# A mixture of experts whose last two blocks reach their tokens by one-hot products, with the gate applied per block

**Trace summary.** How to read it: one execution, slowest core, us unless ns; L and a number is a source line. 1 busy time by engine, 2 the same in 40 slices (tenths; PEclk the granted TensorE clock), 3 DMA queues, 4 the chain that set the end, 5 groups by cost and what they waited for, 6 DMA issues and landing times. The chain is left out here.

```text
span 1986.5 us, 23958 instructions
## 1 busy us (share of the span) xinstructions
PE 1915.9 (96%) x8842; PEld 1557.1 (78%) x8842; DVE 1364.7 (69%) x1452; ACT 897.0 (45%) x995; POOL 502.4 (25%) x260
## 2 busy tenths in 40 slices
PE   7999899999999999999999999999999999999993
PEld 6877787888888878778887787877887887888772
DVE  5438757666676669544055564767999988999895
ACT  3225334322323451232003224136888887887883
POOL 3520014000000005526563644600222211322220
PEclk9999999999999999999999999999999999999997
DMA  5311203656553222223332221234999999999994
GB/s 177 113 64 43 56 22 105 206 176 201 201 170 106 96 93 85 85 106 106 94 97 64 85 85 64 89 138 175 371 369 375 365 367 364 377 384 367 360 363 166
DMA packets 109626, 364.29 MB, mean 183 GB/s; under 512 B 21311, under 2 KB 23662, under 8 KB 83054
## 3 DMA queue, kind: packets, MB, share of 16 engines
q1 hardware_dynamic: 94272, 333.62, 46.8%
q10 hardware_dynamic: 10382, 25.42, 4.0%
q0 software_dynamic: 4896, 4.21, 0.6%
HBM read 353.49 MB, written 23.34 MB: 190 GB/s over the span
## 5 line engine op out<-in xcount | busy, mean ns | idle before, releaser
L3089 DVE TENSOR_TENSOR m_lo<-m_raw,m_hi 128x2048 fp32r<-128x2048 f32 x200 | 449.2, 2285 | 7.5 <-ACT m_hi L3015 7.1
L3015 ACT ACTIVATE m_hi<-m_raw 128x2048 fp32r<-128x2048 f32 x200 | 382.7, 1921 | 102.9 <-DMA m_raw<-in_w_exp_gate_dram 66.8
L264 PE MATMUL ps<-xhi,whi 128*128 128x512 f32 x936 | 374.1, 400 | 7.2 <-DVE xlo L493 3.4
L266 PE MATMUL ps<-xhi,wlo 128*128 128x512 f32 x936 | 366.0, 391 | 0.0
L265 PE MATMUL ps<-xlo,whi 128*128 128x512 f32 x936 | 365.7, 391 | 0.0
L241 POOL TENSOR_SCALAR whi<-raw 128x2048 fp32r<-128x2048 f32 (+1 forms) x55 | 105.2, 1912 | 828.1 <-PE ps L266 722.1
L243 POOL TENSOR_TENSOR wlo<-raw,whi 128x2048 fp32r<-128x2048 f32 (+1 forms) x55 | 255.0, 4637 | 4.6
L264 PE MATMUL ps<-m_hi,xt_hi 128*128 128x512 f32 x544 | 217.2, 399 | 9.0 <-DVE xt_lo L3094 7.5
L264 PEld LDWEIGHTS ps<-xhi,whi 128*128 128x128 f32 x936 | 176.5, 189 | 48.4 <-issue 9.2
L265 PE MATMUL ps<-m_lo,xt_hi 128*128 128x512 f32 x544 | 214.0, 393 | 0.0
L266 PE MATMUL ps<-m_hi,xt_lo 128*128 128x512 f32 x544 | 213.1, 392 | 0.0
(11 more groups left out here) (497 smaller groups left out, 2992.0 us busy)
## 6 DMA issues: line engine op xcount, KB each, us to landing
m_raw<-in_w_exp_gate_dram SPq DMA_DIRECT2D x68, 1024.0 KB, 6.8
m_raw<-in_w_exp_up_dram SPq DMA_DIRECT2D x68, 1024.0 KB, 6.8
m_raw<-in_w_exp_down_dram SPq DMA_DIRECT2D x68, 1024.0 KB, 6.8
raw<-in_w_in_dram SPq DMA_DIRECT2D x42, 1024.0 KB, 5.2
ada_w<-in_w_ada_dram ACTq DMA_DIRECT2D x48, 512.0 KB, 4.3
raw<-in_w_up_dram SPq DMA_DIRECT2D x16, 1024.0 KB, 5.5
raw<-in_w_down_dram SPq DMA_DIRECT2D x16, 1024.0 KB, 5.1
raw<-in_w_o_dram SPq DMA_DIRECT2D x4, 1024.0 KB, 5.2
```

The lines of the kernel that those rows point to most:

```text
L264: nc.tensor.matmul(o, lh, rh, start=start, stop=False)
L266: return nc.tensor.matmul(o, ll, rh, start=False, stop=stop)
L3015: nc.scalar.activation(m_hi[s][:], m_raw[s][:], ACT.Copy).then_inc(m_split, 1)
L3089: nc.vector.tensor_tensor(m_lo[s][:], m_raw[s][:], m_hi[s][:].bitcast(F32), ALU.subtract).then_inc(m_low, 1)
```

**Timings so far.**

| | us |
|---|---|
| three runs, median | 1981.45 |
| the profiled execution, its own time | 1988.31 |
| its span in the trace | 1986.5 |
| TensorE busy | 1915.9 (96%) |
| VectorE busy | 1364.7 (69%) |
| ScalarE busy | 897.0 (45%) |
| GpSimd busy | 502.4 (25%) |

**Computes.**

```python
def hierarchical_moe(h, ...):          # h: (512, 1024)
    weights, expert = ...              # two experts and weights a token
    # the 1024 (token, expert) pairs sorted by expert, each expert's rows
    # padded to blocks of 128 rows; row_token, block_e: tables of that order
    def expert_block(args):
        xb, e = args
        return jnp.dot(jax.nn.silu(jnp.dot(xb, w1[e])) * jnp.dot(xb, w3[e]), w2[e])
    y_pad = lax.map(expert_block, (h_pad, block_e)).reshape(P, D)
    y_assign = y_pad[dest_of_flat].reshape(T, TOP_K, D)
    return jnp.sum(y_assign * weights[:, :, None], axis=1)
# behind it, per token: x = x + gate * mixture ; out = rmsnorm(x, norm_final)
```

**Patch.** GpSimd multiplies each block's rows by the gate's row before it stores them. The last two blocks are not stored: their rows are split and multiplied on TensorE by a one-hot matrix that takes each to its token. DRAM rows that get no store must read as zeros, so SyncE writes zeros over `y_rows` ahead. The pairs of rows are loaded two stores earlier and added on GpSimd. `y_free` is now signalled by GpSimd's product and not by the landing of the store. The products that only spread a column over rows become transposes, in an earlier stage too.

```diff
@@ -936,7 +937,7 @@
                 for t in range(TT):
-                    last = nc.tensor.matmul(ps[:, 1, t * P:t * P + P], tok_root[:, t:t + 1].to_broadcast([P, P]), ident, start=True, stop=True)
+                    last = nc.tensor.transpose(ps[:, 1, t * P:t * P + P], tok_root[:, t:t + 1].to_broadcast([P, P]), ident)
                 last.then_inc(row_full, 1)
@@ -1062,14 +1063,14 @@
                     for h in range(GH):
-                        last = nc.tensor.matmul(heads(c)[:, h], step[:, c, h:h + 1].to_broadcast([P, P]), tri, start=True, stop=True)
+                        last = nc.tensor.transpose(heads(c)[:, h], g_col[:, 0, c, h:h + 1].to_broadcast([P, P]), ident)
                     last.then_inc(rows_pe, 1)
 
                 def betas(c):
                     if c >= 2:
                         pe.wait_ge(kb_dve, c - 1)
                     for h in range(GH):
-                        last = nc.tensor.matmul(heads(4 + c % 2)[:, h], beta[:, c, h:h + 1].to_broadcast([P, P]), ident, start=True, stop=True)
+                        last = nc.tensor.transpose(heads(4 + c % 2)[:, h], beta[:, c, h:h + 1].to_broadcast([P, P]), ident)
                     last.then_inc(beta_pe, 1)
@@ -1111,9 +1112,9 @@
                         nc.tensor.matmul(step_sum, tri, step[:].rearrange("p t h -> p (t h)"), start=True, stop=True).then_inc(cols_pe, 1)
-                        rows(0)
                     else:
                         pe.wait_ge(cols_dve, 1)
+                        rows(0)
                         rows(1)
@@ -2189,6 +2190,9 @@
                     load_expert(sp, e, c, s)
+                sp.wait_ge(xs_pad, 1)
+                for i in range(2 * TT):
+                    sp.dma_start(y_rows[i * P:i * P + P, :].rearrange("p (k n) -> p k n", n=P), xs[:, :, 2 * T:MAIN_PAD]).then_inc(y_blank, 16)
                 sp.wait_ge(xs_done, 1)
@@ -2859,11 +2863,22 @@
         fin_t = place("fin_t", o_raw + K2 * TT * D, [P, TT, D])
-        g_row = place("g_row", o_raw + K2 * TT * D + TT * D, [P, 2, D])
-        
+        g_row = place("g_row", o_raw + K2 * TT * D + TT * D, [P, D])
+        gate_row = place("gate_row", o_yhi + 2 * D, [P, D])
+        y_sent = place("y_sent", o_ylo + 3 * D, [P, D])
+        w_last = place("w_last", o_yhi + 3 * D, [P, 2])
+        r_last = place("r_last", o_yhi + 3 * D + 8, [P, 2])
+        hot_one = place("hot_one", o_yhi + D, [P, T])
+        to_token = place("to_token", o_yhi, [P, 2, T], F32R)
+        y_end = place("y_end", o_ylo, [P, D])
+        end_hi = place("end_hi", o_ylo + D, [P, 2, D], F32R)
+        end_lo = place("end_lo", o_h, [P, 2, D], F32R)
+        end_gate, end_h, end_l, hot_made, end_full, pair_sum, pair_add = (sem(n) for n in (
+            "end_gate", "end_h", "end_l", "hot_made", "end_full", "pair_sum", "pair_add"))
         got = [sem(f"got{t}") for t in range(TT)]
         gain_in, g_full, fin_sq, fin_rstd, out_done = (sem(n) for n in ("gain_in", "g_full", "fin_sq", "fin_rstd", "out_done"))
-        fin = Steps(sem("fin"), "sum", "gate", "add")
+        fin = Steps(sem("fin"), "add")
+        last_w = sem("last_w")
         fin_out, fin_inv = sem("fin_out"), sem("fin_inv")
@@ -2908,10 +2923,12 @@
                     load(final, DOWN_C + i, n, i - 2)
-                sp.wait_ge(m_used, seen(n, -3))
-                sp.dma_start(g_row[:, 1, :], IN["norm_final_2"].unsqueeze(0).partition_broadcast(P)).then_inc(gain_in, 16)
-                sp.wait_ge(y_stored, n * 16)
+                sp.wait_ge(m_used, seen(n, -5))
+                sp.dma_start(g_row[:], IN["norm_final_2"].unsqueeze(0).partition_broadcast(P)).then_inc(gain_in, 16)
+                sp.wait_ge(y_stored, n * 16 - 32)
                 for t in range(TT):
+                    if t == 2:
+                        sp.wait_ge(m_used, seen(n, -3))
                     sp.dma_start(y_got[:, t], y_rows.rearrange("(k t p) d -> t p k d", k=K2, p=P)[t]).then_inc(got[t], 16)
@@ -2924,20 +2941,26 @@
                     pool.wait_ge(y_made, b + 2)
+                    nc.gpsimd.tensor_tensor(y_sent[:], y_out[:], gate_row[:], ALU.mult).then_inc(y_free, 1)
+                    pool.wait_ge(y_free, b + 2)
                     nc.gpsimd.tensor_tensor(p_col[:, 2:3], p_col[:, 0:1], p_col[:, 1:2], ALU.add)
-                    nc.gpsimd.indirect_dma_start(y_rows, bass.IndirectOffsetOnAxis(ap=row_at[:, 0:1], axis=0), y_out[:], None,
+                    nc.gpsimd.indirect_dma_start(y_rows, bass.IndirectOffsetOnAxis(ap=row_at[:, 0:1], axis=0), y_sent[:], None,
                                                  bounds_check=K2 * T - 1, oob_is_err=False).then_inc(y_stored, 16)
                     pool.wait_ge(y_stored, b * 16 + 16)
-                    nc.gpsimd.tensor_tensor(p_col[:, 3:4], p_col[:, 0:1], p_col[:, 1:2], ALU.add).then_inc(y_free, 1)
+                    nc.gpsimd.tensor_tensor(p_col[:, 3:4], p_col[:, 0:1], p_col[:, 1:2], ALU.add)
 
                 pool.wait_ge(tab_made, 1)
-                with pool.Fori(0, NE - 1) as b:
+                pool.wait_ge(g_full, 2)
+                pool.wait_ge(y_blank, 16 * 2 * TT)
+                with pool.Fori(0, NE - 2) as b:
                     rows_stored(b)
                 n = blocks_count(pool)
                 with pool.Fori(NE, BLOCKS) as b:
                     with pool.If(b < n):
-                        rows_stored(b - 1)
-                rows_stored(n - 1)
+                        rows_stored(b - 2)
+                for t in range(TT):
+                    pool.wait_ge(got[t], 16)
+                    nc.gpsimd.tensor_tensor(y_got[:, t, 0, :], y_got[:, t, 0, :], y_got[:, t, 1, :], ALU.add).then_inc(pair_sum, 1)
 
@@ -2984,6 +3007,9 @@
                 last.then_inc(tab_full, 1)
+                for k in range(KT):
+                    last = nc.tensor.transpose(ps[:, LB + k // 4, k % 4 * P:k % 4 * P + P], mod[:, 40 + k:41 + k].to_broadcast([P, P]), ident)
+                last.then_inc(g_full, 1)
                 with pe.Fori(1, NE) as b:
@@ -2992,6 +3018,7 @@
                 pe.wait_ge(ht_l, n)
+                pe.wait_ge(g_full, 2)
                 product(n, -2, (LB, LB + 1), ht_hi, ht_lo, 0)
@@ -3001,11 +3028,25 @@
                     last.then_inc(half_full, 1)
-                for k in range(KT):
-
-                    last = nc.tensor.matmul(ps[:, k // 4, k % 4 * P:k % 4 * P + P], mod[:, 40 + k:41 + k].to_broadcast([P, P]), ident,
-                                            start=True, stop=True)
-                last.then_inc(g_full, 1)
+
+                def to_tokens(t, i):
+                    for j in range(2):
+                        for src in (end_hi, end_lo):
+                            last = nc.tensor.matmul(ps[:, 2 * t + j, :], to_token[:, i, t * P:t * P + P], src[:, i, j * T:j * T + T],
+                                                    start=i == 0 and src is end_hi, stop=i == 1 and src is end_lo)
+                    if i == 1:
+                        last.then_inc(end_full, 1)
+
+                pe.wait_ge(hot_made, 2)
+                pe.wait_ge(end_l, 1)
+                for t in range(TT - 1):
+                    to_tokens(t, 0)
+                pe.wait_ge(end_gate, 3)
+                to_tokens(TT - 1, 0)
+                pe.wait_ge(hot_made, 4)
+                pe.wait_ge(end_l, 3)
+                for t in range(TT):
+                    to_tokens(t, 1)
 
@@ -3053,6 +3094,8 @@
                 round_of(1, -3)
+                act.wait_ge(g_full, 1)
+                nc.scalar.activation(gate_row[:], ps[:, LB:LB + 2, :].rearrange("p b n -> p (b n)"), ACT.Copy).then_inc(g_full, 1)
                 act.wait_ge(tab_made, 1)
@@ -3064,14 +3107,15 @@
                 rows_out(n - 2, seen(n - 1, 3))
-                act.wait_ge(y_free, n)
+                nc.scalar.activation(r_last[:], ridx_f[:, bass.ds(n - 2, 2)], ACT.Copy).then_inc(last_w, 1)
+                nc.scalar.activation(w_last[:], w_slot[:, bass.ds(n - 2, 2)], ACT.Copy).then_inc(last_w, 1)
+                act.wait_ge(end_gate, 1)
+                nc.scalar.activation(end_hi[:, 0], y_out[:], ACT.Copy).then_inc(end_h, 1)
+                nc.scalar.activation(fin_s[:, 1, 0:1], eps_col, ACT.Sqrt)
                 for j in range(2):
-                    act.wait_ge(half_full, j + 1)
-                    ins = nc.scalar.activation(y_out[:, j * T:j * T + T], ps[:, LB + j, :], ACT.Identity, scale=w_slot[:, bass.ds(n - 1, 1)])
-                ins.then_inc(y_made, 1)
-                nc.scalar.activation(fin_s[:, 1, 0:1], eps_col, ACT.Sqrt)
-                act.wait_ge(g_full, 1)
-                nc.scalar.activation(g_row[:, 0, :], ps[:, 0:2, :].rearrange("p b n -> p (b n)"), ACT.Copy).then_inc(g_full, 1)
+                    act.wait_ge(end_gate, 2 + j)
+                    nc.scalar.activation(end_hi[:, 1, j * T:j * T + T], y_end[:, j * T:j * T + T], ACT.Copy).then_inc(end_h, 1)
+
                 def token_squares(t):
@@ -3166,22 +3210,46 @@
                 hidden_low(n)
```

(45 more changed lines are left out.)

**After the run.** Change in run time: +0.39%.

The changed kernel takes 1989.03 us (median of 5 runs, 1987.84 to 1993.17) against 1981.45 us for the kernel before (median of 5 by now, 1979.01 to 1986.21). The ratio is 1.0039, with a 95% interval of 1.0022 to 1.0055: slower, by some 7.6 us.

The account below looks back on a forecast made before the run. VectorE, weight transfers and TensorE were taken as nearly full in the rounds, with the end behind them also mattering. 1981.5 - 12 (end) - 2 (transposes) + 11 (rounds) gave about 1979 us, range 1965 to 1998.

Parts of the forecast that it names:

- the sum of 1979 us: Whole kernel: 1981.5 - 12 (end) - 2 (transposes) + 11 (mixture's rounds), about 1979 us.
- The rounds: Mixture's rounds: GpSimd's product holds back the next m_lo about 1.7 us; costs 0.2 to 0.5 us a round, about 11.
- The start: Earlier than the rounds: transposes in place of products take perhaps 2 us off.
- The 4 MB of zeros: Before the rounds: writing them should hide behind the dispatch.
- The end: Last store to first output product: 22.6 us becomes about 10, saving about 12; loads start some 10 us sooner, GpSimd adds pairs.
- The other side: Rounds: GpSimd's chain becomes longer than the round; 1 us a round costs 31 us, 1998 us; slower by over 0.2%: 0.33.
- the plain case for the rounds: Over 31 rounds, GpSimd's product and VectorE shutting each other out cost 6 to 15 us, about 11.

**Why the prediction was wrong.**

**The outcome.** The kernel became slower by 0.39% (1.0022 to 1.0055) because GpSimd got large instructions that read SBUF where VectorE has little or none of its time to spare, and the two engines shut each other out: 10 us in the rounds, and 8 us at the end, where they ate most of what the new end saves. With the product taken out of the rounds (and `y_out` free again at the store's landing, as before), the changed kernel took 1980.94 us beside 1984.86 us for the kernel before, with the pair additions at the end cut to one column instead 1979.83 us, and with both 1971.6 us. The time lay inside the stated range of 1965 to 1998 us, which was wide; the sum of 1979 us had the wrong sign. Stretch by stretch, by means over the traces: the part before the rounds became 1.8 us shorter, the 33 rounds 10 us longer, the end 2.0 us shorter; together 6 us more, against ratios of 1.0039 and 1.0026 in two measurements, which are 7.7 and 5.2 us.

**The rounds: right, in mechanism and size.** The forecast said that one 128x1024 product a round on GpSimd would hold back VectorE's next split of weights by 1.7 us, against 1.6 us of idle time that can't all be used, and cost about 11 us. The split's mean went from 2285 to 2592 ns, 1.8 us a round; in a typical round it was held back by 1.97 us. VectorE became full, and the rounds went from 568.7 us (mean of four traces without the product) to 578.8 us (mean of four with it): 10 us. The kernel before with one GpSimd instruction of that size added a round, and nothing else of the change, took 1999.8 us beside 1984.86; some 10 us of that lie in the rounds. The agreement to 1 us is partly luck: two traces of the kernel before differ by 9 us over these rounds, and the second has 1.4 us of idle time a round and not 1.6. One row was read loosely: the VectorE product that took 3.77 us in place of 0.69 was said to end with the GpSimd subtraction under it, but it ended 0.54 us behind it, so it had waited for that one's end and then done its work.

The Trainium skill, "SBUF — State Buffer", section "Who interferes with whom", says that a VectorE instruction with two SBUF inputs contends with a GpSimd instruction that reads SBUF, and that one with at most one SBUF input, outside the two-port modes, does not. By that rule the trace agrees: with GpSimd's product beside it the instruction with an operand in PSUM kept its 0.68 us, and the two with both in SBUF took 6.45 us in place of 4.48. The product took 2.42 us there and 2.35 us where VectorE was idle, so the instruction that reads PSUM did not hold it up either.

**The start: near.** Transposes in place of spreading products were given 2 us. Until VectorE's first split of a block's rows (xt_lo), which begins the rounds, the three traces of kernels without them take 1352.6 us on average and the five with them 1350.8 us, 1.8 us less. No run had the transposes alone, so that it is they is argued, not shown. The 4 MB of zeros were to hide, and they cost nothing that can be seen. They are issued from 1312 to 1337 us. From 1330 to 1340 us the DMA share is 1.04 where it was 0.01, and 0.03 in the 10 us behind that, so they have left before the first split at 1350 us, which still comes sooner than before. From it to the second split it is 18.98 us in the changed kernel and 18.95 us before.

**The end: the step that failed.** The forecast was a saving of about 12 us from the earlier loads and the shorter chain, with GpSimd adding the pairs at 2.3 us each, beside the chain. The saving was 2.0 us: from the last block's first split (xt_lo) to the end of the last output product it was 56.05 us and became 54.03 us, means of two traces each. The chain itself was about as short as forecast: with the pair additions cut to one column this stretch took 45.95 us, and 45.20 us with the product gone too, 10 to 11 us less than before. With the additions in full it was 8 to 9 us longer. They take 2.4 us and more each, from 1949.6 to 1960.5 us, and VectorE multiplies, compares and splits for the one-hot matmuls in just that time: four instructions that take 1.23, 0.48, 0.75 and 1.22 us without them took 2.82, 2.64, 2.71 and 3.25 us, 7.7 us more. So VectorE read the down product 7 us after it was done. The forecast had priced this mutual exclusion in the rounds and then left it out of the sum for the end, where it treated GpSimd's additions as if they ran free beside VectorE. With 2 us in place of 12, and the rest of the sum as measured, it would have come to 1988 us.

A small part came on top. TensorE stood idle for 5.94 us for lack of operands, and the granted clock went from 1.00 (2.4 GHz) to 0.50 (1.2 GHz) from 1961 to 1965 us. The first ten one-hot matmuls then came 0.43 us apart, and not 0.23; with no pair additions there was no gap and the clock stayed at 1.00. Two windows of 2 us, of the changed kernel and of the one without pair additions (busy us of each engine, clock, DMA share, GB/s):

```profile
1961.00:1963.00 2.00, 1.23 (x3) 1.07 (x4) 1.93 (x4) 0.00 (x0) 0.00 (x0) 0.50 0.00 0
```
```profile
1961.00:1963.00 2.00, 2.00 (x11) 1.65 (x10) 0.64 (x2) 0.00 (x0) 0.00 (x0) 1.00 0.00 0
```

From VectorE's read of the down product to its first addition of a one-hot result it was 6.02 us and 5.39 us, so this part is worth some 0.6 us.

**The other side.** The strongest way to a slower kernel was put as GpSimd's chain in a round becoming longer than the round, 1 us a round and 1998 us. That did not happen: from 1400 to 1900 us of the changed kernel GpSimd still waited 139 us for its stores to land, and ScalarE never for GpSimd. What made it slower was the plain case for the rounds with most of the gain at the end missing. The chance of 0.45 for faster and 0.33 for slower leaned on those 12 us.

**What to carry to other kernels.**

Before work is moved to GpSimd, look at what VectorE does in that very stretch: if its instructions read only SBUF, add GpSimd's full duration to VectorE's timeline as the most that it can cost, and see if VectorE has that much idle time there. Here 2.4 us of product cost VectorE 1.8 us a round, and four additions of 2.4 us cost it 7.7 us. Do this for every instruction that is moved, at each place where it lands; an engine that is nearly empty by its share of the span is not free if it holds up the one that ends last. Such work costs least under a VectorE instruction that reads PSUM: here that one kept its 0.68 us.

**What the runs showed of the hardware beyond what was expected.**

- The exclusion is no matter of size: GpSimd's 128x1 copy of a row index, 0.39 us on average before, took 1.97 us in the changed kernel's rounds, and its 128x1 addition ahead of the store 2.12 us where it took 1.61. They start just behind the start of one of VectorE's 2.29 us splits and end with it, so each waits out nearly a whole one. The copy's row before:

```profile
L2924 POOL COPY row_at<-ridx 128x1 int32 x29 | 11.4, 392 | 2.3 <-issue 2.2
```

- The two engines take turns when both have work queued: three pair additions took 8.43 us and not the 7.2 us of three at 2.4 us. The 1.23 us between are the 0.48 and 0.75 us of the two VectorE instructions that end in that time. This is worked out from starts and ends; the trace does not mark the waits.
- VectorE's one-input comparison hot_one (128x512 float32 in 0.47 us) was shut out too, 2.64 us. It has a single SBUF tensor operand and a scalar for each partition, so being shut out is not confined to instructions with two tensor operands.
- A stretch that DMA, TensorE and VectorE all nearly fill varied by 9 us between traces of the same kernel (564.20 and 573.47 us); with VectorE full it varied by 1.2 us over four traces of three kernels. One trace of the kernel before was not enough to size a change of 0.4%.
